# A two-layer diffusion trunk: the combined weight blocks of a seven-product FFN moved from VectorE to GpSimd

## What was changed

GpSimd makes the sums S1 to S4 and their low parts, in one loop over all tiles behind its combinations of the activations; VectorE no longer does. The low parts of S2, S1 and S3, one pass over 128x1536 before, are three passes over 128x512. The semaphore `sums` counts eight steps per tile instead of six, and TensorE waits for each block's low part by itself. VectorE's order in a tile is changed: the low parts of A22 and of the next A11 stand ahead of the combination of the first products. On ScalarE the rounding of the last pair of combined activations (`combined(3)`) stands ahead of the SiLU of tile f = 0 instead of behind it, `lone_product` and `gu_high` have other places in the first tile and at a chunk's start, and a SiLU of one column (128x1) before the modulation is left out.

```diff
         A11, S2, S1, S3, A12, S4, A22 = range(7)
-        SUMS = (S2, S1, S3, S4)
+        SUMS = (S1, S2, S3, S4)
...
                     else:
-                        eng.wait_ge(S["sums"], 6 * n + (6 if q == S4 else 5))
+                        eng.wait_ge(S["sums"], 8 * n + 5 + (S2, S1, S3, S4).index(q))
...
                 if q in SUMS:
-                    eng.wait_ge(S["sums"], 6 * seven_at_[l, f] + {S2: 2, S1: 1, S3: 3, S4: 4}[q])
+                    eng.wait_ge(S["sums"], 8 * seven_at_[l, f] + {S2: 2, S1: 2, S3: 3, S4: 4}[q])
...
 
-            def combined(j):
-                eng.wait_ge(S["t_sum"], ac.next("t_sum", 3))
-                act(t_hi[:, :, j, :], t_sum[:, j % 2, :, :], ACT.Copy).then_inc(S["t_hi"], ac.up("t_hi"))
-
             def modulate_seven(l):
+
+                def combined(j):
+                    eng.wait_ge(S["t_sum"], ac.next("t_sum", 3))
+                    act(t_hi[:, :, j, :], t_sum[:, j % 2, :, :], ACT.Copy).then_inc(S["t_hi"], ac.up("t_hi"))
 
                 for n, k in enumerate(PAIRED):
                     eng.wait_ge(S["normed"], ac.next("normed"))
...
                 combined(2)
+                combined(3)
 
             def ffn_seven(l):
                 root()
-                act(ada_row[:, 1:2], ones[:, 0:1], ACT.Silu)
                 if l == 0:
                     eng.wait_ge(S["gain_ready"], ac.next("gain_ready"))
                 modulate_seven(l)
...
                             eng.wait_ge(S[ac.last], ac.ended())
                             eng.sem_inc(S[f"acc_free{r}"], ac.told(f"acc_free{r}"))
                             eng.sem_inc(S["silu_ready"], ac.told("silu_ready"))
-                            if f == 0:
-                                combined(3)
                             tile_of()
                             if f == 0:
                                 gu_high(i)
...
                             continue
                         if f == PLAIN:
                             block_hi(l, f, A12, 0)
-                            lone_product(tile[0] % 2, i, n)
                             act(h_hi[:, 0:KH, HIGH], t_last[:, :, :], ACT.Copy).then_inc(S["t_hi"], ac.up("t_hi"))
+                            gu_high(i - 1)
                             block_hi(l, f, S4, 0)
                             block_hi(l, f, A22, 0)
-                            gu_high(i - 1)
                         elif i == 0:
                             block_hi(l, f, A12, 0)
                             block_hi(l, f, S4, 0)
...
...
                         following = i + 1 < nf
                         if following:
                             block_hi(l, f + 1, A11, n + 1)
-                        if f > PLAIN:
-                            lone_product(tile[0] % 2, i, n)
-                            if i:
-                                gu_high(i - 1)
+                        lone_product(tile[0] % 2, i, n)
+                        if i and f > PLAIN:
+                            gu_high(i - 1)
                         if following:
                             for q in (S2, S1, S3, A12):
                                 block_hi(l, f + 1, q, n + 1)
...
...
                 name = f"w_lo{s}" if q == A22 else "lo_v"
                 ins.then_inc(S[name], v.up(name))
 
-            def combined_sums(l, f):
-
-                s, value = raw_at[l, f]
-                s2, s1, s3, s4 = (as_block(s_sum[:, n, :]) for n in range(4))
-                a11, a12, a21, a22 = (quarter(s, m, j) for m in range(2) for j in range(2))
-                eng.wait_ge(S[f"raw_in{s}"], value)
-                if f > PLAIN:
-                    eng.wait_ge(S["sums"], v.made["sums"])
-                tt(s1, a21, a22, ALU.add).then_inc(S["sums"], v.up("sums"))
-                eng.wait_ge(S["sums"], v.made["sums"])
-                tt(s2, s1, a11, ALU.subtract).then_inc(S["sums"], v.up("sums"))
-                tt(s3, a11, a21, ALU.subtract).then_inc(S["sums"], v.up("sums"))
-                eng.wait_ge(S["sums"], v.made["sums"] - 1)
-                tt(s4, a12, s2, ALU.subtract).then_inc(S["sums"], v.up("sums"))
-
-            def sums_low(l, f, q, n):
-
-                eng.wait_ge(S["blk_hi"], 7 * seven_at_[l, f] + q + n)
-                one, at = KH * P, SUMS.index(q)
-                cols = slice(q % 4 * one, (q % 4 + n) * one)
-                ins = tt(w_lo[q // 4][:, cols], s_sum[:, at:at + n, :].rearrange("p a n -> p (a n)"), w_hi[q // 4][:, cols].bitcast(f32), ALU.subtract)
-                ins.then_inc(S["sums"], v.up("sums"))
-
             def gu_made():
                 ins = tt(gate_up32[:, :], quad[:, 0:2, :].rearrange("p a n -> p (a n)"), quad[:, 2:4, :].rearrange("p a n -> p (a n)"), ALU.mult)
...
                 ins = tt(gs_lo[:, i, :], gate_up32[:, :], gs_hi[:, i, :].bitcast(f32), ALU.subtract)
                 ins.then_inc(S["gu_ready"], v.up("gu_ready"))
 
-            def combine_first(i, n, between, after):
-
+            def combine_first(i, n):
                 banks, _ = seven_banks(i, tile[0] % 2)
                 eng.wait_ge(S["prod"], 7 * n + 2)
                 eng.wait_ge(S["silu2"], 3 * n + 1)
                 tt(both, lone, banks[1], ALU.add).then_inc(S["post"], v.up("post"))
-                between()
                 eng.wait_ge(S["prod"], 7 * n + 3)
                 eng.wait_ge(S["post"], v.made["post"])
                 tt(quad[:, 3, :], both, banks[2], ALU.add).then_inc(S["post"], v.up("post"))
-                after()
                 eng.wait_ge(S["prod"], 7 * n + 4)
                 eng.wait_ge(S["post"], v.made["post"])
                 tt(quad[:, 3, :], quad[:, 3, :], banks[3], ALU.add).then_inc(S["post"], v.up("post"))
...
                 eng.wait_ge(S["post"], v.made["post"])
                 eng.wait_ge(S["gu_ready"], v.made["gu_ready"])
                 gu_made()
-
-            def last_low():
-                eng.wait_ge(S["t_hi"], v.next("t_hi"))
-                ins = tt(h_lo[:, 0:KH, HIGH], t_last[:, :, :], h_hi[:, 0:KH, HIGH].bitcast(f32), ALU.subtract)
-                ins.then_inc(S["t_lo"], v.up("t_lo"))
 
             def ffn_seven(l):
                 rms(D, split_lo)
...
                                 gu_low(i)
-                                combined_sums(l, PLAIN)
                                 block_lo(l, PLAIN, A11)
-                                sums_low(l, PLAIN, S2, 3)
                             continue
                         if f == PLAIN:
                             block_lo(l, f, A12)
-                            combine_first(i, n, last_low, lambda: sums_low(l, f, S4, 1))
+                            eng.wait_ge(S["t_hi"], v.next("t_hi"))
+                            ins = tt(h_lo[:, 0:KH, HIGH], t_last[:, :, :], h_hi[:, 0:KH, HIGH].bitcast(f32), ALU.subtract)
+                            ins.then_inc(S["t_lo"], v.up("t_lo"))
+                            gu_low(i - 1)
                             block_lo(l, f, A22)
-                            gu_low(i - 1)
                         elif i == 0:
                             block_lo(l, f, A12)
-                            sums_low(l, f, S4, 1)
                             block_lo(l, f, A22)
-                            combine_first(i, n, lambda: None, lambda: None)
                         else:
                             combine_last(i - 1, n - 1)
+                            block_lo(l, f, A22)
                             seven_gu(n - 1)
-                            sums_low(l, f, S4, 1)
-                            combine_first(i, n, lambda: gu_low(i - 1), lambda: block_lo(l, f, A22))
-                        if i + 1 < nf:
+                        following = i + 1 < nf
+                        if following:
                             block_lo(l, f + 1, A11)
-                            combined_sums(l, f + 1)
-                            sums_low(l, f + 1, S2, 3)
+                        if i and f > PLAIN:
+                            gu_low(i - 1)
+                        combine_first(i, n)
+                        if following:
                             block_lo(l, f + 1, A12)
                         else:
                             split_lo()
...
                             block_lo(l, f0 + nf, A11)
-                            combined_sums(l, f0 + nf)
-                            sums_low(l, f0 + nf, S2, 3)
 
             def ffn(l):
                 if l in SEVEN:
...
 
+            def combined_sums(l, f):
+
+                s, value = raw_at[l, f]
+                s1, s2, s3, s4 = (as_block(s_sum[:, n, :]) for n in range(4))
+                a11, a12, a21, a22 = (quarter(s, m, j) for m in range(2) for j in range(2))
+                eng.wait_ge(S[f"raw_in{s}"], value)
+                if f > PLAIN:
+                    eng.wait_ge(S["sums"], po.made["sums"])
+                eng.tensor_tensor(s1, a21, a22, ALU.add).then_inc(S["sums"], po.up("sums"))
+                eng.wait_ge(S["sums"], po.made["sums"])
```

(17 more changed lines are left out.)

## What the kernel has to compute

```python
D_MODEL = 1024
D_FF = 2816
def swiglu(h, w_gate, w_up, w_down):
    return (jax.nn.silu(h @ w_gate) * (h @ w_up)) @ w_down
...
h = rmsnorm(x, p["norm_ffn"]) * (1.0 + sc2) + sh2
x = x + g2 * swiglu(h, p["w_gate"], p["w_up"], p["w_down"])
```

## The kernel as it stood

| | |
|---|---|
| median of 3 runs | 1985.35 us (1981.84 to 1986.19) |
| profiled execution, time | 1981.84 us |
| its span | 1980.3 us |
| PE busy | 1890.4 us (95%) |
| DVE busy | 1325.6 us (67%) |
| ACT busy | 631.8 us (32%) |
| POOL busy | 62.8 us (3%) |
| mean granted TensorE clock | 0.977 |
| chain that ended last | PE 83%, DVE 11%, ACT 2%, issue 2% |

### One profiled run, no edit

How to read it: one execution, slowest core, us unless ns; L and a number is a source line. 1 busy time by engine, 2 the same in 40 slices (tenths; PEclk the granted TensorE clock), 3 DMA queues, 4 the chain that set the end, 5 groups by cost and what they waited for, 6 DMA issues and landing times.

```text
span 1980.3 us, 31702 instructions
## 1 busy us (share of the span) xinstructions
PE 1890.4 (95%) x12704; PEld 1784.6 (90%) x12704; DVE 1325.6 (67%) x2101; ACT 631.8 (32%) x902; POOL 62.8 (3%) x96
## 2 busy tenths in 40 slices
PE   6999978989999999998999999999998999999998
PEld 4998756889999999997899889899898999999998
DVE  5977647787747765776646646646647778576675
ACT  2325743232212211213332332322323534243342
POOL 0001020000000000001010010010001200000000
PEclk8999999989999999998999999999998999999999
DMA  8521044324433433423122122222202022332231
GB/s 294 163 67 43 1 150 114 106 64 138 156 110 122 133 128 107 138 75 116 64 74 87 64 74 75 75 71 68 85 30 78 22 86 80 91 86 85 65 91 70
DMA packets 213677, 185.46 MB, mean 94 GB/s; under 512 B 10993, under 2 KB 198833, under 8 KB 213553
## 3 DMA queue, kind: packets, MB, share of 16 engines
q1 hardware_dynamic: 209632, 172.27, 28.0%
q0 software_dynamic: 3616, 11.29, 1.7%
q10 hardware_dynamic: 305, 0.10, 0.0%
HBM read 176.42 MB, written 7.21 MB: 93 GB/s over the span
## 4 chain that ended last, share of the span: by engine, by line
PE 83%; DVE 11%; ACT 2%; issue 2%; SPq 1%; DMA 1%; POOL 0%; DVEq 0%; ACTq 0%; POOLq 0%
PE acc L668 50%; PE mix L1121 6%; PE acc L1121 6%; PE acc L1206 4%; PE acc L1237 2%; PE acc L1253 2%; DVE tbuf L1996 2%; PE mix L752 1%; PE mix L1226 1%; PE mix L1206 1%; PE mix L884 1%; DVE w_lo L1860 1%; DVE h_lo L1946 1%; DVE xT L1970 1%; PE acc L900 1%
## 5 line engine op out<-in xcount | busy, mean ns | idle before, releaser
L668 PE MATMUL acc<-h_hi,w_hi 128*128 128x320 f32 x1504 | 348.8, 313 | 14.0 <-issue 3.8
L668 PE MATMUL acc<-h_lo,w_hi 128*128 128x320 f32 x1504 | 345.8, 311 | 3.4 <-DVE h_lo L1946 2.3
L668 PE MATMUL acc<-h_hi,w_lo 128*128 128x320 f32 x1504 | 344.7, 310 | 0.0
L1315 ACT ACTIVATE w_hi<-raw 128x2048 fp32r<-128x2048 f32 x96 | 183.6, 1913 | 468.3 <-PE acc L668 451.9
L1860 DVE TENSOR_TENSOR w_lo<-raw,w_hi 128x2048 fp32r<-128x2048 f32 x96 | 219.9, 2291 | 147.4 <-ACT w_hi L1315 144.3
L668 PEld LDWEIGHTS acc<-h_hi,w_hi 128*128 128x128 f32 x1504 | 251.9, 189 | 19.0 <-issue 15.7
L668 PEld LDWEIGHTS acc<-h_lo,w_hi 128*128 128x128 f32 x1504 | 252.7, 189 | 6.0 <-DVE h_lo L1946 4.2
L668 PEld LDWEIGHTS acc<-h_hi,w_lo 128*128 128x128 f32 x1504 | 253.4, 189 | 0.0
L1970 DVE SCALAR_TENSOR_TENSOR xT<-acc,mod,xT 128x128 f32<-128x128 f32 (+2 forms) x312 | 117.9, 434 | 123.8 <-PE acc L668 120.5
L1996 DVE SCALAR_TENSOR_TENSOR tbuf<-ada_raw,scond,tbuf 128x256 f32<-128x256 f32 x392 | 172.7, 482 | 7.0
L668 PE MATMUL acc<-gs_hi,w_hi 128*128 128x320 f32 x352 | 80.3, 309 | 1.3 <-DVE gs_lo L2421 1.3
(11 more groups left out here) (448 smaller groups left out, 3853.2 us busy)
## 6 DMA issues: line engine op xcount, KB each, us to landing
ada_raw<-in_l_w_ada_dram SPq DMA_DIRECT2D x68, 512.0 KB, 4.6
raw<-in_l_w_in_dram SPq DMA_DIRECT2D x64, 512.0 KB, 4.4
raw<-in_l_w_gate_dram SPq DMA_DIRECT2D x44, 512.0 KB, 4.0
raw<-in_l_w_up_dram SPq DMA_DIRECT2D x44, 512.0 KB, 5.2
raw<-in_l_w_out_dram SPq DMA_DIRECT2D x24, 512.0 KB, 4.5
raw<-in_l_w_down_dram SPq DMA_DIRECT2D x32, 384.0 KB, 3.6
raw<-in_l_w_ada_dram SPq DMA_DIRECT2D x18, 512.0 KB, 4.6
raw<-in_l_w_down_dram SPq DMA_DIRECT2D x16, 512.0 KB, 6.4
```

The costliest lines, as they stand in the source:

```text
L668: last = mm(acc[:, 2 * r + b, 0:HALF], w[:, k * cols + col:k * cols + col + P], x[:, k, b * HALF:(b + 1) * HALF], start=(k == 0 and n == 0 ...
L1315: act(w_hi[s][:, :], raw[s][:, :], ACT.Copy).then_inc(S[f"w_hi{s}"], ac.up(f"w_hi{s}"))
```

## A guess before measuring

The prediction took TensorE to bound the kernel, with VectorE and ScalarE hidden under it. Its terms, 5.7 + 1.3 + 1.5 + 2 = 10.5 us of loss, gave 1996 us, range 1989 to 2014 us.

## Measured

Run time went up by 1.5%.

The kernel after takes 2013.95 us (median of 4 runs, 2007.88 to 2016.53) against 1983.59 us before (4 runs, 1977.51 to 1986.19). The ratio is 1.0153, with a 95% interval of 1.0119 to 1.0187: slower by about 30 us, or 1.5%. The profiled execution took 2011.71 us with a span of 2010.1 us, 29.8 us more than before.

What follows compares the result with a forecast made beforehand.

Steps and rivals of the forecast that it cites:

- TensorE sets the pace: Where the change acts, TensorE never idles, about 12.3 us a tile; taking work from VectorE gives back next to nothing.
- The start of the FFN: At this FFN's start: SiLU behind the rounding 5.7 us later, table load 1.3 us, lower clock 1.5 us.
- GpSimd's passes: Eight passes over 128x512 per tile, 1.3 us alone and 1.6 us beside VectorE: 10.4 to 12.9 us a tile.
- The cost in the tiles: GpSimd builds up only a small lag within chunks of at most six tiles: 2 us added.
- The upper tail: GpSimd at 15 us a tile: 2.7 us more on each of some 15 tiles less the slack, about 2020 us.
- The way to a faster kernel: GpSimd's last combination ends 6 us earlier and small waits for VectorE in tiles vanish: about 1983 us; chance of faster 0.04.

## Afterwards

### Why the prediction was right on the direction and wrong on where most of the time went

The change moved the sums of weight blocks and their low parts from VectorE to GpSimd, reordered VectorE's work in each tile, and put a rounding ahead of a SiLU on ScalarE. It made the kernel slower by 30 us (1983.59 to 2013.95 us). The main cause, about 20 us of it, is in the seven-product tiles: VectorE's passes with both operands in SBUF took about twice as long while GpSimd worked (686 to 1397 ns on average for 128x512), and the new order put four such passes ahead of the combination that frees TensorE's bank. TensorE waited 16.9 us for it by the list of its waits. With VectorE's order alone changed, so that two of the four passes stood behind that combination, the kernel took 1992.58 us and that wait was 0.4 us.

The forecast was 1996 us with a range that ended at 2014 us. Point by point:

- That TensorE sets the pace, and that work taken from VectorE gives nothing back, was right. With the start put back, VectorE's order changed as said, and the passes still on GpSimd, the kernel took 1983.35 us against 1985.16 us before, ratio 0.9992 (0.9973 to 1.0010).
- The start of the FFN, forecast at 5.7 us for the rounding that now stands ahead of the SiLU, 1.3 us for the table load and 1.5 us for a lower clock, 8.5 us in all: the mechanism was right, and only the lower clock was sized 1 us too small. The trace shows TensorE's pause longer by 6.93 us and 2.5 us lost at the lower clock behind it. With the start alone put back the kernel went from 2013.95 to 2004.32 us, 9.6 us less.
- GpSimd's passes, forecast at 1.3 us alone and 1.6 us beside VectorE, 10.4 to 12.9 us a tile (eight times 1.6 is 12.8): right. The medians were 1.3 to 1.9 us, and a tile took GpSimd 12.1 us.
- The cost in the tiles, forecast at 2 us as a lag of GpSimd: this step failed, in size and in mechanism. It measured 16.9 us as waits and 21.4 us as the gain of changing VectorE's order, and none of TensorE's waits names GpSimd. The forecast took from the trace that GpSimd's 128x320 pass grew from 873 to 1227 ns beside VectorE, and charged this to GpSimd alone; it left out the other side, that VectorE is held up too. It also held that VectorE hides under TensorE, and priced what the new order delays at the FFN's start only: it did not walk through VectorE's new order in a tile up to the instruction that TensorE waits for.
- The upper tail, 2020 us by a GpSimd of 15 us a tile, held about the right number for a reason that did not occur. That the measured time still lies inside the range, at its very end (2013.95 against 2014), is luck and no merit of the tile term.
- The way to a faster kernel had two conditions, and neither came true. GpSimd's last combination of activations was to end 6 us earlier, but it ended at the same place, and the rounding behind it began at 1550.50 us against 1550.32 us. The small waits for VectorE in the tiles were to vanish, but they grew to 16.9 us.

That VectorE is held up stood in the trace before as well. While GpSimd made its combinations of the activations, a pass of VectorE over 128x640 took up to 1.43 us, and 0.82 us when GpSimd was idle:

```profile
1535.71 0.88 POOL L2794 TENSOR_TENSOR t_sum<-h_plain,t_sum 128x320 f32<-128x320 f32 x1
...
1535.84 1.43 DVE L2373 TENSOR_TENSOR h_lo<-h_plain,h_hi 128x640 fp32r<-128x640 f32 x1
...
1538.11 0.82 DVE L2373 TENSOR_TENSOR h_lo<-h_plain,h_hi 128x640 fp32r<-128x640 f32 x1
```

Neither half of the main cause is enough alone. With VectorE's order as in the changed kernel but GpSimd's passes cut to 128x4, which leaves out most of their work, the kernel took 1992.5 us, VectorE's passes over 128x512 were back at 707 ns, and TensorE's waits for that combination were gone. With GpSimd's passes full and VectorE's order changed, the slow passes stayed (1435 ns) and the waits fell to 0.4 us all the same, at 1992.58 us. Both kernels still had the pause of 8.6 us at the FFN's start. The loss is a queue: from the last combination of one tile, which needs its seventh product, to the first combination of the next, VectorE took 7.8 us, and three of the next tile's seven products of TensorE come behind that. So a tile took 13.7 to 14.0 us instead of 12.3 us.

### What to carry to other kernels

Before moving passes from VectorE to GpSimd, price both engines: GpSimd's passes at their own time, and VectorE's remaining passes that read two operands from SBUF at about twice theirs (here 686 to 1397 ns on average, with single ones at 1790 ns). Then follow VectorE's queue to the instruction that TensorE waits for, and keep only what must be there ahead of it; here moving two passes behind one short add was worth 21 us. On ScalarE, look at what stands ahead of an activation that frees a bank, and keep a table load in a gap: one rounding and one load in the wrong place cost 9.6 us.

### What the runs showed of the hardware

Which passes of VectorE slow down beside GpSimd depends on where their operands lie. With both in SBUF, 128x512 went from 686 to 1397 ns and 128x640 from 820 to 1498 ns; with one in PSUM, 128x640 took 814 ns before and 821 ns after, and 128x320 484 and 474 ns. The Trainium skill, in "SBUF — State Buffer", section "Who interferes with whom", says that a VectorE `tensor_tensor` with both inputs in SBUF contends with a GpSimd operation that reads SBUF, while one with at most one SBUF input does not. The trace agrees, with these numbers.

GpSimd is slowed in turn: a pass over 128x512 took 1.27 us at its shortest, with medians of 1296 to 1874 ns by operation. Where two such passes overlapped in the traces read here, the one that began first kept its time and the later one was held up. GpSimd's longest passes are cases of it (kernel after):

```profile
1732.04 2.29 DVE L1856 TENSOR_TENSOR w_lo<-raw,w_hi 128x2048 fp32r<-128x2048 f32 x1 [0.82 <-ACT w_hi L1315]
...
1732.15 3.35 POOL L2757 TENSOR_TENSOR s_sum<-raw 128x512 f32<-128x512 f32 x1
```

VectorE's pass of 2.29 us took what it takes without GpSimd (2293 ns on average before), and GpSimd's ended 1.2 us behind it. The other way round, a GpSimd pass that began at 1778.16 us kept 1.29 us, and VectorE's pass over 128x512 from 1778.26 us took 1.74 us. This is read from overlaps; no run was made to test it.

A pause of 8.6 us was followed by a granted clock of 0.81 over the next 14 us, beginning with matmuls at the 1.2 GHz level (one per 0.27 us until about 1559 us, then one per 0.15 us); with the pause at 1.5 us the same stretch was at 1.00, the 2.4 GHz level. In the kernel after, a wait of 2.08 us at 1579.67 us was also followed by a dip, to 0.68 over 5 us; with the start put back a wait of 2.1 us in the same tile was not (1.00). The runs leave the difference open.
